# Overflow dispatch in the experts' last turn, and one expert's down weights in a spare buffer

**Profiler page.** The page is one execution under the profiler, slowest core; times in us unless marked ns, Lnnn a source line. Parts: engine busy times, 40 slices in busy tenths (PEclk is TensorE's granted clock), DMA queues, the critical chain, the costliest instruction groups (busy, mean ns, idle before and its releaser), DMA issues. The chain is left out here.

```text
span 2296.7 us, 44721 instructions
## 1 busy us (share of the span) xinstructions
PE 2000.7 (87%) x17308; PEld 1341.8 (58%) x17308; DVE 793.7 (35%) x2071; ACT 497.3 (22%) x1053; POOL 94.1 (4%) x126
## 2 busy tenths in 40 slices
PE   6999999999998787787779989999987787777687
PEld 4466655666546666666654445554566666666553
DVE  2444556544414422221213346550144222222122
ACT  4333233333113000000003224330120000000122
POOL 1110111110100000000001000000000000000010
PEclk9999999999999998998889999999999988888879
DMA  3413323223054999999995011104079999999930
GB/s 98 106 52 66 80 53 80 51 58 79 18 205 171 418 424 427 426 427 425 427 420 202 19 51 32 27 23 170 32 286 424 425 426 428 425 428 425 420 128 37
DMA packets 170930, 511.90 MB, mean 223 GB/s; under 512 B 60064, under 2 KB 127840, under 8 KB 137824
## 3 DMA queue, kind: packets, MB, share of 16 engines
q1 hardware_dynamic: 143776, 485.41, 54.9%
q10 hardware_dynamic: 24768, 16.94, 2.3%
q0 software_dynamic: 2304, 8.39, 1.1%
HBM read 485.86 MB, written 24.81 MB: 222 GB/s over the span
## 5 line engine op out<-in xcount | busy, mean ns | idle before, releaser
L381 PE MATMUL bank<-w_ring,big 128*32 128x128 f32 x8064 | 311.5, 315 | 135.6 <-DMA w_ring<-in_moe_w_down 133.7
L381 PEld LDWEIGHTS bank<-w_ring,big 128*32 128x32 f32 x8064 | 272.4, 125 | 189.2 <-DMA w_ring<-in_moe_w_down 120.3
L1996 PE MATMUL bank<-hT,w_ring 128*128 128x512 f32 x768 | 343.2, 598 | 0.0
L365 PE MATMUL bank<-scratch,big 128*128 128x128 f32 x1920 | 263.2, 293 | 12.6 <-DVE dest_now L304 12.6
L365 PEld LDWEIGHTS bank<-scratch,big 128*128 128x128 f32 x1920 | 240.3, 204 | 41.7 <-issue 41.3
L439 DVE TENSOR_TENSOR um<-bank,half 128x128 f32<-128x128 f32 x128 | 37.4, 292 | 591.0 <-ACT sg L477 590.4
L1996 PEld LDWEIGHTS bank<-hT,w_ring 128*128 128x128 f32 x768 | 142.7, 191 | 160.1 <-issue 160.1
L1378 PE MATMUL bank<-w_ring,big 128*128 128x512 f32 x400 | 175.3, 597 | 2.7 <-PEq L47 2.7
L398 PE MATMUL bank<-w_ring,hTe 128*32 128x256 f32 x2016 | 136.0, 387 | 43.7 <-DVE hTe L451 43.7
L481 ACT ACTIVATE y<-bank 128x256 f32<-128x256 f32 x128 | 49.2, 384 | 450.0 <-PE bank L398 423.3
L1378 PEld LDWEIGHTS bank<-w_ring,big 128*128 128x128 f32 x400 | 75.7, 192 | 95.1 <-issue 95.1
(11 more groups left out here) (350 smaller groups left out, 2386.8 us busy)
## 6 DMA issues: line engine op xcount, KB each, us to landing
w_ring<-in_moe_w_gate_up SPq DMA_DIRECT2D x127, 2048.0 KB, 23.8
w_ring<-in_moe_w_down SPq DMA_DIRECT2D x127, 1024.0 KB, 23.7
rows_out<-y ACTq DMA_DIRECT2D x516, 32.0 KB, 6.7
w_ring<-in_gdn_w_in SPq DMA_DIRECT2D x16, 1024.0 KB, 6.4
w_ring<-in_gdn_w_in SPq DMA_DIRECT2D x16, 512.0 KB, 4.5
w_ring<-in_ple_w_gate SPq DMA_DIRECT2D x16, 512.0 KB, 12.6
w_ring<-in_mla_w_out SPq DMA_DIRECT2D x12, 512.0 KB, 8.1
w_ring<-gdn_decay_rows SPq DMA_DIRECT2D x8, 512.0 KB, 9.7
```

Of the source, the lines that this page charges most:

```text
L365: last = pe.matmul(g.bank[k // 4][:, P * (k % 4):P * (k % 4 + 1)], dealt(g.xn[:, t, :])[:, k, :], m.sel[:, t, :], start=t == 0, stop=t == ...
L381: last = pe.matmul(g.bank[2 + j][32 * q:32 * q + 32, 0:P].rearrange("p (h c) -> p h c", h=2), m.xT[side][:, k, SLOTS * e:SLOTS * (e + 1)], ...
L1996: last = pe.matmul(g.bank[PROJ[tile]][:, :], weights(tile)[:, k, :], g.hT[:, k, :], start=k == 0, stop=k == KD - 1)
```

**Timings so far.**

| what | us |
|---|---|
| median of 3 runs | 2296.21 (2295.47 to 2303.88) |
| the profiled execution | 2298.43 |
| its span in the profile | 2296.7 |
| TensorE matmul busy | 2000.7 (87%) |
| VectorE busy | 793.7 (35%) |
| ScalarE busy | 497.3 (22%) |
| wait for `moe_w_down` transfers on the chain that ended last | 12% of the span |

**Computes.**

```python
def routed_experts(ht, expert_idx, expert_w, w_gate_up, w_down):
    ...
    def expert_block(args):
        xb, e = args
        gu = xb @ w_gate_up[e]
        return (jax.nn.silu(gu[:, :MOE_FF]) * gu[:, MOE_FF:]) @ w_down[e]
    ...
    contrib = out[dest].astype(jnp.float32) * w_sorted[:, None]
    return jax.ops.segment_sum(contrib, tok_sorted, num_segments=t).astype(ht.dtype)

def reference(...):
    for i in range(DEPTH):
        ...
        x = x + hierarchical_moe(h, moe_router_group[i], moe_router_expert[i],
                                 moe_w_gate_up[i], moe_w_down[i])
        gate = jax.nn.sigmoid(rms_norm(x, norm_ple_g[i]) @ ple_w_gate[i])
        x = x + (p[i] @ ple_w_proj[i]) * gate
    return rms_norm(x, final_norm_g)
```

**Modification.** Gate and up of expert 62 still stream in the last turn, but its down weights are loaded once, ahead of the turns, into the upper half of `free`, a part of `big` that the mixer's output leaves; `cmp`, which stood there, moves to `scratch`. VectorE selects the slots of the first overflow block at the end of turn 14, and TensorE dispatches it in three parts in turn 15, always, whether there is an overflow block or not. After the last turn TensorE turns `p`, VectorE copies it, the overflow blocks come next (the first without selection and dispatch), and all eight products of `p` follow them.

```diff
@@ -250,7 +250,7 @@
     m.xT = [free[:, 1024 * i:1024 * (i + 1)].rearrange("p (k s) -> p k s", k=KD) for i in range(2)]
     m.sel, m.sel1 = (g.scratch[:, 512 * i:512 * (i + 1)].rearrange("p (t s) -> p t s", t=T) for i in range(2))
     m.at, m.picked = (g.scratch[:, 1024 + 256 * i:1280 + 256 * i].rearrange("p (t e) -> p t e", t=T) for i in range(2))
-    m.cmp = free[0:1, 3584:4096].rearrange("p (b e) -> p b e", b=8)
+    m.cmp = g.scratch[0:1, 1024:1536].rearrange("p (b e) -> p b e", b=8)
     m.destq, m.desto = sb("dest_now", [P, 2, T]), sb("dest_over", [P, 2, T])
     m.sg = [sb(f"sg{i}", [P, 64]) for i in range(2)]
     m.um = [sb(f"um{i}", [P, 2, 64]) for i in range(2)]
@@ -262,6 +262,7 @@
 
     m.gu.append(g.hT[:, :, :].rearrange("p k (a f) -> p (k a) f", f=2 * FF))
     m.dn.append(sb("last_down", [P, 2, D])[:, :, :])
+    m.dn.append(free[:, 2048:4096].rearrange("p (i d) -> p i d", i=2))
 
     m.yd = nc.dram_tensor("rows_out", [ROWS, D], F32, kind="Internal").ap()
     m.zeros = m.rank[:, :, :].rearrange("p t e -> p (t e)")
@@ -308,7 +309,7 @@
 FIRST_ROWS = 4
 
 
-def experts_programs(g, m, a, layer, ple_w, pp):
+def experts_programs(g, m, a, layer, ple_w, pp, over):
 
 
 
@@ -337,7 +338,10 @@
 
         with sp.Fori(1, PASSES - 1) as it:
             load_turn(it)
-        load_turn(PASSES - 1, NBUF - 1)
+        load_turn(PASSES - 1, NBUF - 2)
+        sp.wait_ge(S["gu"], EXPERTS - NBUF - 1)
+        sp.dma_start(m.gu[NBUF - 2], a["moe_w_gate_up"][layer, EXPERTS - 2].rearrange("(p k) f -> p k f", k=KD))\
+            .then_inc(loaded[NBUF - 2], 16)
         sp.wait_ge(S["dn"], EXPERTS - NBUF)
         load_ple_proj(sp, a, s, layer, m.ple_in[layer])
         sp.wait_ge(S["dn"], EXPERTS - NBUF + 1)
@@ -369,7 +373,8 @@
 
         def gate_up(it, side, i):
             j, buf, e = i % 2, buffer(it, i), place(it, i)
-            pe.wait_ge(loaded[buf], 32 if buf == NBUF else 32 * (it + 1))
+            streamed = 32 * it + 16 if is_int(it, PASSES - 1) and e == NBUF - 2 else 32 * (it + 1)
+            pe.wait_ge(loaded[buf], 48 if buf == NBUF else streamed)
             if i == 0:
                 pe.wait_ge(S["xT"], 2 * it + 2)
             if not (is_int(it, 0) and i < 2):
@@ -385,6 +390,8 @@
         def down(it, i):
 
             j, b, r = buffer(it, i), NBUF * it + i, i % 2
+            if is_int(it, PASSES - 1) and j == NBUF - 2:
+                j = NBUF + 1
             pe.wait_ge(S["h2"], b + 1)
             if not (isinstance(b, int) and b < 2):
                 pe.wait_ge(S["hT"], b - 1)
@@ -404,6 +411,8 @@
                 gate_up(it, side, i)
                 if not is_int(it, PASSES - 1):
                     dispatch(it + 1, ((0, 1, 2), (3, 4), (5, 6), (7,))[i])
+                elif i < 3:
+                    overflow_dispatch(pe, g, m, over, 0, ((0, 1, 2), (3, 4, 5), (6, 7))[i])
                 down(it, i)
 
         turn(0, 0)
@@ -413,9 +422,8 @@
             turn(2 * h + 1, 1)
         turn(PASSES - 2, 0)
         turn(PASSES - 1, 1)
+        pe.wait_ge(over["xT"], 1)
         turn_p(pe, g, m, s, layer, pp)
-        for n in range(2):
-            p_product(pe, g, s, pp, n)
 
     def vector_turn(dve, it, side):
         def turned(it, side, h):
@@ -445,6 +453,8 @@
                               m.sg[j][:, :].unsqueeze(1).to_broadcast([P, 2, 64]), ALU.mult).then_inc(S["h2"], 1)
             if i in (1, 3) and not is_int(it, PASSES - 1):
                 turned(it + 1, 1 - side, i // 2)
+            if i == 2 and is_int(it, PASSES - 1):
+                overflow_turned(dve, g, m, over, 0, layer)
             dve.wait_ge(S["ht"], b + 1)
             if not early:
                 dve.wait_ge(S["dn"], b - 1)
@@ -456,6 +466,8 @@
                 finish_route(dve, m, g, S["finished"], i)
             if i == 3 and not is_int(it, PASSES - 1) and not is_int(it, PASSES - 2):
                 select(dve, m, m.destq, P, S["sel"], 4 * (it + 3), (S["xt"], 2 * it + 4))
+            if i == 3 and is_int(it, PASSES - 2):
+                select(dve, m, m.desto, SLOTS, over["sel"], 0, (S["xt"], 2 * PASSES))
 
     def vector(dve):
         vector_turn(dve, 0, 0)
@@ -465,6 +477,9 @@
             vector_turn(dve, 2 * h + 1, 1)
         vector_turn(dve, PASSES - 2, 0)
         vector_turn(dve, PASSES - 1, 1)
+        for k in range(2):
+            dve.wait_ge(pp["p_turned"], k + 1)
+            dve.tensor_copy(s.pT[:, k, :], g.bank[k][:, :]).then_inc(pp["pT"], 1)
 
     def scalar_turn(act, it):
         first = isinstance(it, int) and it == 0
@@ -489,11 +504,6 @@
         with act.Fori(1, PASSES - 1) as it:
             scalar_turn(act, it)
         scalar_turn(act, PASSES - 1)
-        for k in range(2):
-            act.wait_ge(pp["p_turned"], k + 1)
-            act.activation(s.pT[:, k, :], g.bank[k][:, :], ACT.Copy).then_inc(pp["pT"], 1)
-        for n in range(2):
-            take_p(act, g, s, pp, n)
 
     programs = Memory()
     programs.sync, programs.tensor, programs.vector, programs.scalar = sync, tensor, vector, scalar
@@ -511,13 +521,32 @@
     load_expert(sp, m, a, layer, 0, e, m.over_w[layer])
 
 
-def overflow_programs(g, m, a, layer, experts, pp):
-
-
-    tag = f"over{layer}"
-    names = "sel xt xT gu sg um h2 ht hT dn y out".split()
-    S = {n: g.sem(f"{tag}_{n}") for n in names}
+def overflow_dispatch(pe, g, m, S, b, ks):
+
+    if 0 in ks:
+        pe.wait_ge(S["sel"], 4 * b + 4)
+    for k in ks:
+        for t in range(T):
+            last = pe.matmul(g.bank[0][:, SLOTS * k:SLOTS * (k + 1)], dealt(g.xn[:, t, :])[:, k, :], m.sel[:, t, 0:SLOTS],
+                             start=t == 0, stop=t == T - 1)
+    if KD - 1 in ks:
+        last.then_inc(S["xt"], 1)
+
+
+def overflow_turned(dve, g, m, S, b, layer):
     gcol = g.gains[:, 2 + layer, :].unsqueeze(2).to_broadcast([P, KD, SLOTS])
+    dve.wait_ge(S["xt"], b + 1)
+    dve.tensor_tensor(m.xT[0][:, :, 0:SLOTS], g.bank[0][:, 0:KD * SLOTS].rearrange("p (k s) -> p k s", k=KD),
+                      gcol, ALU.mult).then_inc(S["xT"], 1)
+
+
+def overflow_semaphores(g, layer):
+    return {n: g.sem(f"over{layer}_{n}") for n in "sel xt xT gu sg um h2 ht hT dn y out".split()}
+
+
+def overflow_programs(g, m, a, layer, experts, S):
+
+
 
     def sync(sp):
         sp.wait_ge(experts.S["finished"], FINISHED[4])
@@ -527,63 +556,65 @@
             load_overflow(sp, m, a, layer, it)
 
     def tensor(pe):
-        pe.wait_ge(experts.S["finished"], FINISHED[4])
-        n = overflow_blocks(pe, m)
-        with pe.If(n > 0), pe.Fori(0, n) as it:
-            pe.wait_ge(pp["p_taken"], 2)
-            pe.wait_ge(S["sel"], 4 * it + 4)
-            for k in range(KD):
-                for t in range(T):
-                    last = pe.matmul(g.bank[0][:, SLOTS * k:SLOTS * (k + 1)], dealt(g.xn[:, t, :])[:, k, :], m.sel[:, t, 0:SLOTS],
-                                     start=t == 0, stop=t == T - 1)
-            last.then_inc(S["xt"], 1)
-            pe.wait_ge(m.over_w[layer], 32 * (it + 1))
-            pe.wait_ge(S["xT"], it + 1)
+        def block(b):
+            pe.wait_ge(m.over_w[layer], 32 * (b + 1))
+            pe.wait_ge(S["xT"], b + 1)
             for k in range(KD):
                 w = m.gu[0][:, k, :].rearrange("p (h a c i) -> p i a h c", h=2, a=2, i=2)
                 for q in range(4):
                     last = pe.matmul(g.bank[2][32 * q:32 * q + 32, 0:P].rearrange("p (h c) -> p h c", h=2),
                                      m.xT[0][:, k, 0:SLOTS], w[:, q // 2, q % 2], start=k == 0, stop=k == KD - 1)
             last.then_inc(S["gu"], 1)
-            pe.wait_ge(S["h2"], it + 1)
+            pe.wait_ge(S["h2"], b + 1)
             pe.matmul(g.bank[4][:, 0:2 * SLOTS], m.h2[0][:, :, :].rearrange("p h c -> p (h c)"),
                       g.sel[:, :, :].rearrange("p i s -> p (i s)"), start=True, stop=True).then_inc(S["ht"], 1)
-            pe.wait_ge(S["hT"], it + 1)
+            pe.wait_ge(S["hT"], b + 1)
             for n in range(2):
                 for q in range(4):
                     last = pe.matmul(g.bank[6][32 * q:32 * q + 32, 0:256], m.hTe[0][:, n, :],
                                      m.dn[0][:, n, 256 * q:256 * (q + 1)], start=n == 0, stop=n == 1)
             last.then_inc(S["dn"], 1)
-            pe.wait_ge(S["y"], it + 1)
+            pe.wait_ge(S["y"], b + 1)
+
+        pe.wait_ge(experts.S["finished"], FINISHED[4])
+        n = overflow_blocks(pe, m)
+        with pe.If(n > 0):
+            pe.wait_ge(experts.S["y"], EXPERTS)
+            block(0)
+        with pe.If(n > 1), pe.Fori(1, n) as it:
+            overflow_dispatch(pe, g, m, S, it, range(KD))
+            block(it)
 
     def vector(dve):
+        def block(b):
+            dve.wait_ge(S["gu"], b + 1)
+            dve.wait_ge(S["sg"], b + 1)
+            dve.tensor_tensor(m.um[0][:, :, :], g.bank[2][:, 64:128].unsqueeze(1).to_broadcast([P, 2, 64]),
```

(44 more changed lines are left out.)

**Outcome.** Change in run time: -0.28%.

The changed kernel takes 2290.67 us (2283.15 to 2293.8, 13 runs), the kernel before, timed beside it, 2295.47 us (2291.25 to 2303.93, 13 runs): a ratio of 0.9972, 95% interval 0.9959 to 0.9984, or 6.4 us by the ratio. In a second comparison of the same two programs it was 0.9963 (0.9947 to 0.9979), 8.5 us. The gain is small but outside the noise, and between half and three quarters of the forecast 11.7 us.

The account below looks back on a forecast made before the run. The weight stream was taken to bound the turns, TensorE's own chain what follows the last turn. 2296.2 - 15.5 (second layer) + 3.8 (first layer) = 2284.5 us, between 2278 and 2291 in 8 of 10 cases.

Parts of the forecast that it names:

- 15.5 us saved in the second layer: Second layer: 21 us leave, 4.5 us come back in the last turn and 1 us behind the overflow block.
- 3.8 lost in the first: First layer, without overflow block: pays 4.5 us of dispatch for nothing, gets back under 1 us from the earlier copy.
- from there to the overflow block: Second layer, after the last turn: two products (6.7 us), dispatch (12.0), rescaling (0.6) leave, copy 1.7 earlier: 21 us saved.
- the move of the overflow block's dispatch: Second layer: 12.0 us of dispatch leave the stretch behind the last turn and return in that turn, delaying its end 4.5 us.
- the dispatch lengthens each last turn by about 4.5 us: Last turns: dispatch takes 7 to 12 us, partly hidden in the wait for h and stream slack; turn's end 4.5 us later.
- The price of the instructions: Last turn: the dispatch's 64 instructions estimated at 110 to 190 ns each, so 7 to 12 us.
- the one on the products of `p`: Second layer: two products (6.7 us) move behind the overflow block, mostly while its rows are stored and gathered; 1 us lost.
- the earlier copy of `p` by VectorE: After the last turn: the copy ends some 1.7 us earlier; the first layer gets back under 1 us from it.
- the 1 MB of down weights is worth nothing: End of the weight stream: shortened 2.4 us at full rate, but TensorE doesn't wait for expert 62; worth almost nothing.

**Why the prediction was right in its direction and too high in its gain.**

The forecast was 2284.5 us with a range of 2278 to 2291; measured were 2290.67, inside the range at its upper edge. The sum was 15.5 us saved in the second layer, 3.8 lost in the first; the timed comparisons give 6.4 and 8.5 us net. That the time still fell inside the range is in part luck: a missing cost was partly made up for by terms that were too pessimistic. A second trace of the changed kernel, whose two stretches (from the first gate and up of each layer's last turn to the turning of the gathered rows) give nearly the timed gain, shows which:

| us against the kernel before | forecast | second trace |
|---|---|---|
| second layer: last turn, with the dispatch | +4.5 | +4.5 |
| from there to the overflow block | -21.0 | -21.6 |
| the block | 0 | -1.4 |
| from the block to the turning of the gathered rows | +1.0 | +4.9 |
| first layer: last turn, with the dispatch | +4.5 | +2.9 |
| from there to the turning of the gathered rows | -0.7 | +3.2 |
| sum | -11.7 | -7.5 |

The main cause of the gain is the move of the overflow block's dispatch from behind the last turn into it, in the second layer. With the dispatch and its rescaling alone put back behind the turn, the kernel took 2299.48 us against 2299.03 of the kernel before (ratio 1.0008, 0.9995 to 1.0021), where the changed kernel has 0.9963 and 0.9972. There it costs 12 us at a granted clock of 0.56 to 0.59, in the last turn 7.7 us for the same 64 instructions at the full clock, part of them in time that was idle. This step was right. The prediction left out that the block behind it also gets faster: its instructions ran at a granted clock of 0.76 before and 1.00 after the change, 6.3 and 4.9 us, and with the dispatch put back at 0.50 and 7.6 us.

That the dispatch lengthens each last turn by about 4.5 us was right for the second layer: 24.2 and 24.4 us without it, 28.9 with it, at granted clocks of 0.78 and 0.79. That the first layer, without an overflow block, pays it for nothing was right too, but not in full: its last turn took 26.0 and 26.8 us without the dispatch and 27.2 to 29.0 with it at about the same clock (and 24.5 without it in a trace at 0.92). With the dispatch left out of the first layer the kernel took 2284.24 us instead of 2289.03, 3.2 us less by the ratios, with overlapping intervals. The price of the instructions, put at 110 to 190 ns, was 120 ns at the full clock and 222 ns at half of it.

The step that failed is the one on the products of `p`. The prediction said that the two products put behind the overflow block come back mostly while its rows are stored and gathered, 1 us lost, and that the move saves 6.7 us ahead. It put nothing for the control flow that the change needs. Behind the block TensorE idles 4.2 to 4.8 us ahead of the products, with no engine or transfer that it waits for, where the kernel before idled 0.72 us. From the end of the block's down product to the turning of the gathered rows, 12.8 us became 17.6: 4.8 us lost, not 1. The cause is the changed control flow of TensorE's program: one loop over all blocks had become a branch for the first and a loop for the others, which is skipped. With the skipped loop alone left out, the idle was 0.71 us, the stretch 12.5 us, and the kernel took 2280.68 us against 2289.03, a ratio of 0.9927 to the kernel before: the forecast gain and more. So the two products do come back there for nothing, as predicted, once the jump is gone: TensorE then waited 1.23 us for the gathered rows. That the skipped code makes the sequencer fetch instructions anew is the likeliest reading: the programs with the skipped loop have 62 packets in the instruction queue in one execution, those without it (the kernel before, and the changed one with the loop left out) 60, and one packet (0.02 MB) falls into the idle. But such packets also fall into stretches without an idle, at 2191 us with the loop left out and at 2210 us before the change, and a longer program needs more of them in any case; the runs show that the loop causes the idle, not by what step. The Trainium skill, in "Runtime: NRT & Kernel Launch", section "Instruction fetch mechanics", says that a taken branch to code outside what is already fetched forces a transfer of it before execution goes on. The traces fit that rule, without showing the transfer to be what TensorE waited for.

A like cost stands in the first layer. The prediction gave back up to 1 us there for the earlier copy of `p` by VectorE. Before, TensorE waited 2.51 us for ScalarE's copy and then had all six products in a row; after, it idled 2.58 us in one trace and 5.08 to 5.70 in four others, though the copy had ended 1.7 us before the products began in the first and 4.2 in the second. The kernel before had two products ahead of the branches; that they covered the jump is the likely reason, as with those two put ahead again the first layer's stretch was 42.0 us (before: 41.6; changed: 44.0 and 47.8), and the kernel took 2285.49 us. Whether the second loop alone makes the first layer's idle isn't shown: with it left out one trace had 2.20 us. So the part of the change that was to save 5.7 us in the second layer (two products moved) is worth nothing there, and the first layer is slower by it. The copy by VectorE did what it was to do: with the two products right behind it they waited 0.94 to 0.95 us, not 2.51 and 2.65. What the products cost ahead of the block was also read too high: 6.7 us at a granted clock of 0.54 in that one trace, 3.7 us at 1.00.

That the 1 MB of down weights is worth nothing was right: with it streamed again the kernel took 2290.03 us, a ratio of 0.9961 against 0.9963. The last two experts never waited for weights. One small part of the change has no run of its own: ScalarE's wait for the stored rows, now behind the block's matmuls. It can't have held the block up before, as ScalarE began 0.02 us after the block's gate and up ended (2205.42 and 2205.44 us).

The first pair of traces alone would have told another story, 15.3 us gained. In the trace after the change the last turn of the second layer ran at a granted clock of 0.93, in the second trace at 0.79, 25.1 and 28.9 us; and the first layer's idle was the short one.

**What to carry to other kernels.**

Work that is moved into an engine's idle stretch is priced with the control flow that the move needs: a first pass peeled off a loop leaves a jump over the loop, and here that jump cost about 4 us behind the executed block, with no ready work ahead of it. Keep some ready work of that engine ahead of such a jump: with two products there again, the first layer's stretch was 42.0 us instead of 44.0 and 47.8. Work made unconditional is paid also where the condition is never met, and a gain under one per cent isn't read off one pair of traces.

**What the runs showed that was not expected.**

A stretch without any wait can still idle: 4.2 to 5.7 us ended by "issue" on TensorE behind skipped code, in ten of eleven places in six traces (2.58 us in the other), and 0.71 us with no skipped loop behind an executed block. Of two traces of one program, the same 24 instructions took 2.87 us in one and 5.33 us in the other, at granted clocks of 1.00 and 0.50, both behind a wait for weights of 2.2 to 2.8 us. And moving the dispatch out from ahead of the overflow block made that block's own instructions faster, 7.6 us at a granted clock of 0.50 against 4.9 at 1.00.
